# Five loads of a group spread over five items, and FFN weight casts cut in halves, in a hybrid attention and mLSTM encoder layer

## What was changed

`load_bw` and `load_out` are cut into four functions, and the five loads of a group are issued at five successive places of kind "both" (I = 8G - 12 to 8G - 8), each behind a new wait of SP for `pe_S >= 2T`, the count of score blocks that TensorE has finished: SP can't run ahead of the attention there. The first two groups are loaded at the stage's start as before; the third now comes at T = 16 and 19. The casts are halved: 88 of 64 rows, at each T with T % 4 == 1 from 33 on.

```diff
-                    def load_bw(G):
+                    def load_kb(G):
                         j, q, s = G // 4, 3 - G % 4, G % 3
                         if G >= 3:
                             sp.wait_ge(pe_p1, 8 * (G - 2))
                         sp.dma_start(out=Kb[s][:], in_=qk_s[4 + j][:, q * 1024:(q + 1) * 1024]).then_inc(bw_in[s], 16)
+
+                    def load_vb(G):
+                        j, q, s = G // 4, 3 - G % 4, G % 3
                         sp.dma_start(out=Vb[s][:], in_=vm_s[j][:, q * 8:q * 8 + 8, :]).then_inc(bw_in[s], 16)
 
-                    def load_out(og):
+                    def load_qk(og, part):
                         j, q, s = og // 4, og % 4, og % 3
-                        if og >= 3:
+                        if og >= 3 and part == 0:
                             sp.wait_ge(pe_num, 8 * (og - 2))
-                        sp.dma_start(out=QK[s][:, 0], in_=qk_s[j][:, q * 1024:(q + 1) * 1024]).then_inc(out_in[s], 16)
-                        sp.dma_start(out=QK[s][:, 1], in_=qk_s[4 + j][:, q * 1024:(q + 1) * 1024]).then_inc(out_in[s], 16)
+                        sp.dma_start(out=QK[s][:, part], in_=qk_s[4 * part + j][:, q * 1024:(q + 1) * 1024]).then_inc(out_in[s], 16)
+
+                    def load_vo(og):
+                        j, q, s = og // 4, og % 4, og % 3
                         sp.dma_start(out=Vo[s][:], in_=vm_s[j][:, q * 8:q * 8 + 8, :]).then_inc(out_in[s], 16)
...
-                        if kind == "both" and I % 8 == 4:
-                            G = (I + 12) // 8
-                            if G < 16:
-                                load_bw(G)
-                            if 4 <= G < 20:
-                                load_out(G - 4)
+                        if kind == "both":
+                            G, part = (I + 4) // 8 + 1, (I + 4) % 8
+                            if part < 5:
+                                sp.wait_ge(pe_S, 2 * T)
+                            if G < 16 and part == 0:
+                                load_kb(G)
+                            if 2 <= G < 16 and part == 1:
+                                load_vb(G)
+                            if 4 <= G < 20 and part in (2, 3):
+                                load_qk(G - 4, part - 2)
+                            if 4 <= G < 20 and part == 4:
+                                load_vo(G - 4)
...
-                    def cast_ffn(i):
-                        rs, src, dst = slice(i // 2 * 128, i // 2 * 128 + 128), (wg_d, wu_d)[i % 2], (wg_s, wu_s)[i % 2]
+                    def cast_ffn(i, half):
+                        r0 = i // 2 * 128 + 64 * half
+                        rs, src, dst = slice(r0, r0 + 64), (wg_d, wu_d)[i % 2], (wg_s, wu_s)[i % 2]
                         pool.dma_start(out=dst[rs, :], in_=src[rs, :]).then_inc(wcast, 16)
...
-                        if T % 8 == 5 and 4 <= T // 8 < 48:
-                            cast_ffn(T // 8 - 4)
+                        if T % 4 == 1 and 8 <= T // 4 < 96:
+                            cast_ffn(T // 8 - 4, T // 4 % 2)
```

More of the change, by code:

```diff
@@ L783, in sp_stage2 @@
                     sp.wait_ge(pool_kv, 2 * NT)
-                    load_bw(0)
+                    load_kb(0)
+                    load_vb(0)
                     load_q(1)
-                    load_bw(1)
+                    load_kb(1)
+                    load_vb(1)
                     for T in range(NS):
@@ L810, in sp_stage2 @@
                         if T == 497:
-                            sp.wait_ge(wcast, 16 * 44)
+                            sp.wait_ge(wcast, 16 * 88)
                             wait_M_left(sp)
@@ L864, in pool_stage2 @@
                         if T == 498:
-                            pool.wait_ge(wcast, 16 * 44)
+                            pool.wait_ge(wcast, 16 * 88)
                             wait_M_left(pool)
```

## The computation

```
h    = modulate(rms_norm(x), sh1, sc1);  proj = h @ w_in
y_attn = attention(q, k, v)            # 8 query heads, 2 kv heads, head size 64, 4096 keys, softmax
y_mem  = bidirectional_mlstm(...)      # 4 heads of 128, forward and backward recurrence over chunks
x = x + g1 * (concat(y_attn, y_mem) @ w_out)
h = modulate(rms_norm(x), sh2, sc2)
x = x + g2 * ((silu(h @ w_gate) * (h @ w_up)) @ w_down)
return rms_norm(x)
```

## Baseline

| what | us |
|---|---|
| time before, median of 3 runs (2550.2 to 2859.67) | 2550.7 |
| the profiled execution's own time | 2561.04 |
| its span, on the slowest core (5) | 2559.4 |
| spans of the eight cores | 2534.6 to 2559.4 |
| ScalarE's exponentials, busy (x1024) | 947.0 |
| TensorE busy | 2286.6 |
| granted TensorE clock, mean of the cores | 0.976 to 0.982 |

### Profiler output for the unedited kernel

How to read it: one execution, slowest core, us unless ns; L and a number is a source line. 1 busy time by engine, 2 the same in 40 slices (tenths; PEclk the granted TensorE clock), 3 DMA queues, 4 the chain that set the end, 5 groups by cost and what they waited for, 6 DMA issues and landing times.

```text
span 2559.4 us, 53353 instructions; the slowest of 8 cores (2534.6 to 2559.4 us)
## 1 busy us (share of the span) xinstructions
PE 2286.6 (89%) x19094; PEld 1186.5 (46%) x19094; DVE 1052.4 (41%) x1988; ACT 1359.6 (53%) x1739; POOL 446.8 (17%) x724
## 2 busy tenths in 40 slices
PE   3899999877788888887888789999999999999996
PEld 1444444444455555454555444444444444444442
DVE  1765665211245555555544332424242414251522
ACT  0345544699899899998999951212121212121210
POOL 1333332101133332232221200101010101010100
PEclk8999999999999999999999999999999999999998
DMA  9633331502454453453321164343535352525251
GB/s 168 150 80 83 95 97 42 124 18 51 65 98 85 78 89 76 58 81 83 76 51 39 41 153 147 107 148 112 152 108 156 104 160 100 164 96 168 90 141 41
DMA packets 135343, 254.32 MB, mean 99 GB/s; under 512 B 17520, under 2 KB 53616, under 8 KB 133872
## 3 DMA queue, kind: packets, MB, share of 16 engines
q1 hardware_dynamic: 116096, 196.24, 27.6%
q0 software_dynamic: 18992, 54.67, 12.1%
HBM read 242.55 MB, written 57.71 MB: 117 GB/s over the span
## 4 chain that ended last, share of the span: by engine, by line
PE 58%; ACT 29%; issue 7%; DVE 2%; DMA 2%; ACTq 1%; another core or an unknown queue 0%; POOL 0%; SPq 0%; DVEq 0%; POOLq 0%
ACT s_PT L1066 27%; PE psall L1424 12%; PE psall L1430 12%; PE psall L1397 12%; PE psall L367 5%; PE psall L1376 4%; PE psall L385 2%; PE psall L909 2%; PE psall L398 2%; PE psall L374 2%; PE psall L928 1%; DMA s_xt<-x 1%; PE psall L403 1%; PE psall L118 1%; ACTq L1065 1%
## 5 line engine op out<-in xcount | busy, mean ns | idle before, releaser
L1066 ACT ACTIVATE s_PT<-psall 128x1024 bf16<-128x1024 f32 x1024 | 947.0, 1092 | 54.2 <-PE psall L909 46.9
L909 PE MATMUL psall<-s_q_t,s_KT 64*128 64x512 bf16 x2048 | 408.2, 392 | 155.5 <-ACT s_PT L1066 143.7
L928 PE MATMUL psall<-s_Vaug,s_PT 128*128 128x65 bf16 x8192 | 348.7, 196 | 15.3 <-issue 14.2
L1476 ACT ACTIVATE s_sg<-psall 128x512 f32<-128x512 f32 x176 | 104.9, 596 | 469.8 <-PE psall L1424 469.8
L928 PEld LDWEIGHTS psall<-s_Vaug,s_PT 128*128 128x128 bf16 x8192 | 285.6, 99 | 132.0 <-issue 131.8
L1424 PE MATMUL psall<-s_KT,s_wgt 128*128 128x512 bf16 x1408 | 334.3, 380 | 2.6 <-ACT s_KT L1463 2.6
L1430 PE MATMUL psall<-s_KT,s_wut 128*128 128x512 bf16 x1408 | 333.9, 380 | 0.0
L1397 PE MATMUL psall<-s_wdT,s_hid 128*128 128x512 bf16 x1408 | 309.8, 379 | 0.9 <-DVE s_hid L1544 0.9
L1544 DVE TENSOR_TENSOR s_hid<-s_sg,psall 128x512 bf16<-128x512 f32 x176 | 120.9, 687 | 456.7 <-PE psall L1430 456.7
L909 PEld LDWEIGHTS psall<-s_q_t,s_KT 64*128 64x128 bf16 x2048 | 111.2, 93 | 292.8 <-issue 254.0
L1424 PEld LDWEIGHTS psall<-s_KT,s_wgt 128*128 128x128 bf16 x1408 | 138.0, 98 | 169.6 <-issue 4.5
(11 more groups left out here) (176 smaller groups left out, 2405.1 us busy)
## 6 DMA issues: line engine op xcount, KB each, us to landing
s_wgt<-wg_s SPq DMA_DIRECT2D x176, 256.0 KB, 3.0
s_wut<-wu_s SPq DMA_DIRECT2D x176, 256.0 KB, 2.9
s_xt<-x SPq DMA_DIRECT2D x62, 512.0 KB, 6.9
s_xt<-w_ada POOLq DMA_DIRECT2D x32, 256.0 KB, 6.5
s_QK<-qk_s SPq DMA_DIRECT2D x32, 256.0 KB, 7.0
s_mb<-mix_s SPq DMA_DIRECT2D x8, 1024.0 KB, 5.4
out<-s_Osb POOLq DMA_DIRECT2D x16, 512.0 KB, 3.0
out<-s_x2b POOLq DMA_DIRECT2D x16, 512.0 KB, 3.0
```

The lines of the kernel that those rows point to most:

```text
L909: mm = pe.matmul(ps[2 * sl + e][:, :], KT[hp:hp + 64, kt * 128:(kt + 1) * 128], q_t[qb % 2][hp:hp + 64, pr, :], start=True, stop=True)
L928: mm = pe.matmul(ps[4 + 2 * e][:, qs * 65:(qs + 1) * 65], PT[g % 6][:, e * 512 + qs * 128:e * 512 + (qs + 1) * 128], Vaug[:, kt, e, :], st ...
L1066: act.activation(out=PT[g % 6][:], in_=psall[:, sl * 1024:(sl + 1) * 1024], func=AF.Exp, scale=0.125).then_inc(act_exp, 1)
L1476: act.activation(out=sg[n % 2][:], in_=ps[2 * (j % 2)][:, :], func=AF.Silu).then_inc(act_sg, 1)
```

## Expected

ScalarE's exponentials were taken to set stage 2's pace. Core 5's terms, (17.8 + 8.0 + 4.7 + 2) x 1.14, gave 37 us, but core 4's 22 limited the gain: 2530.6 from the profile, 2528.7 from the median; forecast 2531 (2516 to 2553).

## On the chip

The kernel now needs 0.86% less time.

The changed kernel takes 2533.0 us in the median of four runs (2529.45 to 2734.49), the kernel before 2554.4 us in four runs beside them; the ratio is 0.9914 with a 95% interval of 0.9887 to 0.9940, so about 22 us less, within 2%. The forecast was 2531 (2516 to 2553).

What follows compares the result with a forecast made beforehand.

Steps and rivals of the forecast that it cites:

- The waits beside the groups: Stage 2, beside the groups' loads: ScalarE's idle there taken as gone, 17.8 us on core 5, bounds 0 and 17.8.
- The inference from one broken `weigh` to late instructions: Beside group 9: TensorE's 4.75 us stop before a `weigh`'s 16th matmul was read as instructions arriving late by DMA.
- T = 330: Stage 2, 1146 to 1166 us, at the 1.5 MB load: core 5's 8.0 us idle taken as gone, bounds 0 and 8.0.
- T = 300: Stage 2, at two single-float stores and group 14's loads: half of core 5's 9.4 us gone, 4.7, bounds 0 and 9.4.
- rival A: Only half helps: waits beside groups 3 to 9 partly stay, single-float stores alone make T = 300's; 2541 us, chance 0.18.
- It takes two piles at once: Stage 2: TensorE stops only where SP's loads meet `w_ada` parts on GpSimd's queue, or three 512 KB loads near 1146.
- Rival B: No change: the late thing isn't behind the loads, or waits as long behind a single one; 2550.7 us, chance 0.12.
- C: Slower: each of 35 loads beside groups 3 to 9 holds TensorE a bit; +20 us, 2571, chance 0.06.
- The waits for `pe_S` and the casts' issues at nothing: Stage 2: SP's new waits and GpSimd's 44 more cast issues cost zero; upper bound for the casts 8 us.
- Stage 5 starts as before: After stage 2: the casts' total bytes and last place stay, so stage 5 starts as before, its length taken as unchanged.
- Another core becomes the slowest: Core 5 gains 37 us, to span 2522; core 4 gains 22, to 2529, so the kernel gains about 30.
- The signs I had named: Among others: stage 2 near 965 to 975 us on every core, DMA share below 0.9 in each 5 us beside groups.

Runs made afterwards that it cites:

- E1: The changed kernel with whole casts again, so only the loads are spread: 2537.2 us, ratio 0.9932.
- E12: The kernel before plus SP's wait for `pe_S` ahead of each group's five loads, still issued one behind the other: 15.9 us at the groups; no time given.
- E7: The changed kernel with `gv` turned on TensorE and stored as rows of 512 B instead of single floats: ratio 0.9877, median 2523.2 us.
- E5: The changed kernel with 4, 8, 12 and 16 added 256 KB stores on SP's queue at four late places: no idle at any; no time given.
- E9: The changed kernel with eight added loads on SP at four places, alone or beside casts, parts of `w_ada` or both: no stop; no time given.
- E2: The kernel before with only the casts halved: ratio 1.0027.
- E4: The changed kernel with the two stores of 1024 single floats cut into sixteen of 128, at every second item from T = 262: ratio 1.0093.
- E6: The kernel before with one of four parts of each `w_ada` block loaded: 2.6 us left at the groups, mean span 2535.0 us.

## Afterwards

### Why the prediction was right, and where it was not

- **The waits beside the groups** (17.8 us on core 5, taken as gone). Right: 14.6 to 0.8 in the mean, and E1 and E12 show that it is the spreading. The inference from one broken `weigh` to late instructions is now shown, by the places (multiples of 256 instructions) and the packets. The size is less sure than it looks: the execution that the waits were read from was the unluckiest of those recorded.
- **T = 330** (8.0, taken as gone). Right: 2.5 to 0.2 in the mean.
- **T = 300** (half of the window). The term that failed. On cores 4 and 5 it looks right (idle of 12.9 and 9.4 became 6.7 and 5.3), but the mean of the eight went only from 11.4 to 10.4. The wait isn't shared between loads and stores: it goes when the 4-byte stores go and the loads stay (E7), which is what rival A had said of this place. I read two cores where eight differed.
- **"It takes two piles at once."** Not reproduced by E5 and E9. What the runs show is the burst's part: 14.6 us become 0.8 with the loads spread, and no kernel with the loads spread and held lost more than 1.2 there. That parts of w_ada and casts have one as well is likely, not shown: 2.6 us are left without three of four parts of w_ada, 4.4 without the casts, 8.5 with them halved, and beside group 9 one core stops in each of these three, where all eight do in before and in E12; but each is one execution, and those of before differ among themselves by 14 us in the mean of the cores. Why that mix moves only 120 GB/s with full engines, while the added ones moved 311, is open, and so is why a single packet of instructions waits behind it.
- **Rival B** falls with the 22 us, **C** too: no short stops came in place of the long. **A** was right at T = 300 and wrong beside the groups.
- **The waits for `pe_S` and the casts' issues at nothing.** Right in stage 2. "Stage 5 starts as before", and is unchanged, was one of my steps, and it failed: with 88 casts the drain at the end is 3.6 us shorter, a gain that I didn't foresee. In the casts' favour there is nothing else (E1, E2).
- **Another core becomes the slowest.** Right: core 5 gained 38 us, the kernel 31.5 by spans (2559.4 to 2527.9), where I had 37 and 30. But the core that is slowest now is 6, not 4, which gained 30.0 where I had 22. And the total is nearer than its terms: half of the wait at T = 300 would have been 5.7 us of the mean 11.4 and was 1.0, the drain was missing with 3.6, errors of opposite sign. The forecast also took core 4's 22 us, read from the unluckiest execution, off the median; what a core gains usually is about 14 us, and the slowest core 19. That 2531 met 2533 so closely is in part luck.
- **The signs I had named.** Stage 2 is 966 to 975 us on every core, as said. The share "below 0.9 in each 5 us" was too strict: 0.90 stands twice in the windows above, without a wait.

### What to carry to other kernels

When TensorE stops on "issue" in the midst of equal matmuls, count its instructions from stop to stop and lay the instruction queue's packets beside them; if it is a late block, spread the transfers that stand there and tie each to the pace of the computation, as a spread that may run ahead gave only part (5.7 us left against 0.8). Look at all cores, and at more than one execution, before pricing such waits. And where an engine is to keep its pace, try storing single floats as rows, turned first: here that took 10 us a core away.

### What the hardware showed that I had not expected

- A store of 128 floats of 4 B each costs about 3 us, with ScalarE or TensorE stopped, and the same data in rows of 512 B costs next to nothing (E4, E7).
- TensorE's instructions are hardly ever fetched more than one block ahead: a block's packet starts after TensorE has begun the block before it, at 782 of 784 blocks of stage 2 in before, and 2.7 us after that in the median (counted as in E12).
- Sixteen stores of 256 KB at once, 328 GB/s on a core, cost ScalarE nothing (E5).
- GpSimd's last drain takes 10.5 or 6.9 us (9.1 in E6, 7.6 in E9), the same on every core, by how many or which transfers it issued much earlier, not in the order of their number.
